# One unit order changed in a two-layer decoder trunk: split parts of the first step, t2 sums ahead of the low part, powers in pieces, forget weights through DRAM

## The chip, the cores and the metric

The kernel runs on one core of a Trainium2 chip. The metric is the device time of one execution in microseconds. TensorE is PE in the rows, its weight loads PEld; VectorE is DVE, ScalarE ACT, GpSimd POOL, SyncE SP.

## The reference

x is 512 x 2048, float32. Two layers follow each other, each `x = x + layer(x)`:

```python
# A: h = rms_norm(x, g); u, v, z = split(h @ w_in, 3)          w_in: 2048 x 12288
u = gelu(u); v = rms_norm(gelu(v), v_norm_g)
mixed = einsum('gts,bcsgd->bctgd', tril(w_s), v) + b_s       # 16 groups, chunks of 128
y = (u * mixed * silu(z)) @ w_out                            # w_out: 4096 x 2048
# B: q, k, v, z, f = split(h @ w_in, ...)                     w_in: 2048 x 8208, 16 heads of 128
q = rms_norm(q, q_norm_g); k = rms_norm(k, k_norm_g)         # per head
cum = cumsum(log_sigmoid(f + f_bias))
p = softmax(mask(q @ k.T * scale + cum[t] - cum[s]))
y = (p @ v * silu(z)) @ w_out                                # w_out: 2048 x 2048
```

## The kernel before

**Products.** Every float32 product is made of three matmuls: each operand is split into a high part (rounded to the type fp32r) and a low part (the rest), and high x high, high x low and low x high are summed (L1210 to L1212). The two input projections are made in 20 units, u = 0 to 19: units 0 to 3 make v of layer A, 4 to 11 make u and z of layer A, 12 to 19 make layer B's q, k (kind "qk": 12, 14, 16, 19) and v, z (kind "vz": 13, 15, 17, 18). The code's UB is 12 and VU is 4. A unit makes 512 rows of 1024 columns with 2 x 2 blocks and seven block products instead of eight, so that blocks of weights are first added and results are combined afterwards.

**Steps.** A unit has two phases (ph 0 and 1) of eight steps (k = 0 to 7, 256 rows of the weights each). In phase 0 of an ordinary unit TensorE makes four products per step (`first_half`: 24 matmuls of 512 columns, into the PSUM pairs pP, pX, pY, pR in this order), in phase 1 three (`second_half`: 18 matmuls, x2h and x2l). In units 0 and 12 ("first") it is three and four. A step g goes through:
- SyncE: `load_step`, two loads into raw (four buffers in layer A, three in layer B). A buffer is loaded again when the low part made from it is ready (`lo1_ready`). In phase 1 one of its quarters is the stored t2 sum.
- VectorE: `sums` adds weight blocks in place (L1642, phase 1 L1644); `sum_t2` (L1651) makes one more sum, t2, in two buffers by turns, which phase 1 of the same unit needs. It waits until the sum of two steps before has been stored.
- ScalarE: `high` (L725) waits until the step before last is done on TensorE, since u_hi has two buffers, and makes the high part. `store_t2` (L730) issues the store of the t2 sum of step k - 1; it stands behind `high(k)`. In the rows the tile t2 is named t, and its DRAM copy t_rows.
- VectorE: `low` (L1657) makes the low part, which releases TensorE's step.

**Between units.** When a unit ends, ScalarE copies pP into eU (`end_leave`, L811), and VectorE combines three times (`sums_end`: L1720, L1722, L1728; `c21_ready`, `c22_ready`, `c12_ready`). Step 0 of the next unit writes pP, pX, pY and pR again, and waits before pX for the first of these, before pY for the third. The order on VectorE is written by hand in the unit loops, one step ahead: sums(k+1), low(k), at k = 0 also sums_end, then sum_t2(k+1), then the step's share of the work on the unit before. That work is, at steps 1 to 4 on ScalarE: in units 1 to 4 `v_gate` (two GELUs L820 and two squares L826, of which the second waits for the first by `vsq_ready`), in units 5 to 11 `z_gate` (steps 2 and 3, four functions), in units 13, 15 and 17 `qk_square`, in the others of layer B `v_scale_b` and `z_tanh`. Unit 12 has its own, similar loop.

**q and k.** For each of four parts ScalarE squares (`qk_square`), VectorE sums (`qk_sum`, steps 2 to 5), then one `qk_mean` and one GpSimd power of 32 columns (`qk_power`, L572, exponent -1/2) serve all four, `qk_scale` scales the result and `qk_norm` applies it from step 6 on. The last q and k (unit 19) have this done during the output stage.

**Forget weights.** The 16 forget columns of B's weights (2048 x 16) are loaded by GpSimd in unit 14 in rows of 64 bytes (wf_raw), split by ScalarE in step 7 of its phase 0 (`wf_high`, L1062 and L1063), and used on TensorE in phase 1.

Between units 11 and 12 stands the output product of layer A (L1367 to L1369), and after unit 19 attention with the output product of layer B.

## Time and profile before

| | |
|---|---|
| median of 3 runs | 2358.54 us (2357.53 to 2359.57) |
| the profiled execution | 2359.33 us, span 2357.4 us |
| TensorE busy | 2277.1 us (97%) |
| VectorE busy | 1617.6 us (69%) |
| ScalarE busy | 1065.7 us (45%) |
| GpSimd busy | 144.8 us (6%) |
| granted TensorE clock, mean | 0.996 |

How to read it: busy time of TensorE is the union of its matmuls, whose ends are modelled, so short idling between them is partly hidden; the start times tell it better. A timeline row has the start (us from the start of the span), the duration, the engine, the line, the operation, out<-in with sizes, and in brackets the idle time before it and what ended it. ACTq rows are the issue of a DMA by ScalarE's queue. The granted clock is a share of 2.4 GHz.

### The profile page before, as it was taken

How to read it: one execution, taken by the hardware profiler on the slowest of the kernel's cores; microseconds unless marked ns; L12 is line 12 of the kernel's file. 1: busy time of each engine (PE TensorE's matmuls, PEld its weight loads, DVE VectorE, ACT ScalarE, POOL GpSimd, SP SyncE). 2: the span in 40 equal slices, each digit the busy share in tenths (PEclk: the TensorE clock that was granted, in tenths of full speed). 3: DMA queues.
4: the chain of work that ended last, by engine and by line, in shares of the span. 5: the costliest groups of instructions: out<-in, count | busy, mean ns of one | idle time of the engine just before them, and what ended most of it. 6: DMA issues, size and time to landing. Idle time of an engine off the chain costs nothing.

```text
span 2357.4 us, 26512 instructions
## 1 busy us (share of the span) xinstructions
PE 2277.1 (97%) x10413; PEld 1857.8 (79%) x10413; DVE 1617.6 (69%) x1676; ACT 1065.7 (45%) x1319; POOL 144.8 (6%) x197
## 2 busy tenths in 40 slices
PE   6999999999999999999999989999999999999999
PEld 5787788788788878878888867777777777778887
DVE  8778777877877777763222467875877777566665
ACT  5755545454544444552222534443454444344432
POOL 0011011000000000000000000110110100111000
PEclk9999999999999999999999999999999999999999
DMA  7678777776776777765444566695686687834333
GB/s 243 225 252 269 242 249 237 227 241 211 243 231 216 234 219 240 237 223 167 99 115 114 128 139 171 197 278 160 200 276 206 193 280 229 306 124 161 107 94 116
DMA packets 233084, 477.49 MB, mean 203 GB/s; under 512 B 19872, under 2 KB 26576, under 8 KB 231936
## 3 DMA queue, kind: packets, MB, share of 16 engines
q1 hardware_dynamic: 191056, 366.53, 51.6%
q0 software_dynamic: 18768, 67.28, 8.1%
q10 hardware_dynamic: 23136, 41.98, 4.8%
q8 instruction: 82, 1.34, 0.2%
q14 instruction: 42, 0.34, 0.0%
HBM read 393.90 MB, written 81.82 MB: 202 GB/s over the span
## 4 chain that ended last, share of the span: by engine, by line
PE 74%; DVE 11%; issue 6%; DMA 6%; ACT 2%; POOL 1%; SPq 0%; DVEq 0%; ACTq 0%; POOLq 0%
PE ps L1210 16%; PE ps L1212 15%; PE ps L1211 15%; PE ps L1368 5%; PE ps L1367 5%; PE ps L1369 5%; DVE u_lo L1657 4%; DMA t_rows<-t 3%; PE ps L1590 3%; PE ps L1592 2%; PE ps L1591 2%; ACT u_hi L725 2%; DVE raw L1642 2%; PE ps L1457 1%; PE ps L1513 1%
## 5 line engine op out<-in xcount | busy, mean ns | idle before, releaser
L725 ACT ACTIVATE u_hi<-raw 128x1536 fp32r<-128x1536 f32 (+1 forms) x320 | 544.7, 1702 | 800.4 <-PE ps L1212 767.7
L1657 DVE TENSOR_TENSOR u_lo<-raw,u_hi 128x1536 fp32r<-128x1536 f32 (+1 forms) x320 | 647.1, 2022 | 253.1 <-ACT u_hi L725 252.3
L1210 PE MATMUL ps<-u_hi,x1h 128*128 128x512 f32 x1280 | 511.1, 399 | 51.3 <-DVE u_lo L1657 45.5
L1211 PE MATMUL ps<-u_lo,x1h 128*128 128x512 f32 x1280 | 501.9, 392 | 0.0
L1212 PE MATMUL ps<-u_hi,x1l 128*128 128x512 f32 x1280 | 501.5, 392 | 0.0
L1210 PE MATMUL ps<-u_hi,x2h 128*128 128x512 f32 x960 | 380.2, 396 | 2.9 <-DVE u_lo L1657 2.3
L1212 PE MATMUL ps<-u_hi,x2l 128*128 128x512 f32 x960 | 374.6, 390 | 0.0
L1211 PE MATMUL ps<-u_lo,x2h 128*128 128x512 f32 x960 | 374.5, 390 | 0.0
L1210 PEld LDWEIGHTS ps<-u_hi,x1h 128*128 128x128 f32 x1280 | 242.1, 189 | 130.2 <-DVE u_lo L1657 67.5
L1212 PEld LDWEIGHTS ps<-u_hi,x1l 128*128 128x128 f32 x1280 | 242.1, 189 | 52.0
L1211 PEld LDWEIGHTS ps<-u_lo,x1h 128*128 128x128 f32 x1280 | 242.3, 189 | 47.9
L1851 DVE TENSOR_TENSOR w_lo<-w_raw,w_hi 128x512 fp32r<-128x512 f32 x128 | 88.2, 691 | 211.2 <-ACT w_hi L940 211.2
L1210 PEld LDWEIGHTS ps<-u_hi,x2h 128*128 128x128 f32 x960 | 180.6, 188 | 41.6 <-DVE u_lo L1657 5.1
L1642 DVE TENSOR_TENSOR raw<-raw 128x1024 f32<-128x1024 f32 x160 | 194.8, 1217 | 26.6 <-DMA raw<-in_b_w_in_dram 26.6
L1212 PEld LDWEIGHTS ps<-u_hi,x2l 128*128 128x128 f32 x960 | 180.6, 188 | 37.9
L1211 PEld LDWEIGHTS ps<-u_lo,x2h 128*128 128x128 f32 x960 | 180.8, 188 | 36.5
L1367 PE MATMUL ps<-w_hi,yhl 128*128 128x512 f32 x448 | 175.5, 392 | 0.0
L940 ACT ACTIVATE w_hi<-w_raw 128x512 fp32r<-128x512 f32 x128 | 80.4, 630 | 209.2 <-PE ps L1369 207.2
L1369 PE MATMUL ps<-w_hi,yhl 128*128 128x512 f32 x448 | 174.4, 389 | 0.0
L1368 PE MATMUL ps<-w_lo,yhl 128*128 128x512 f32 x448 | 174.3, 389 | 0.0
L1651 DVE TENSOR_TENSOR t<-raw 128x512 f32<-128x512 f32 x160 | 109.9, 687 | 48.8 <-DMA t_rows<-t 47.6
L1644 DVE TENSOR_TENSOR raw<-raw 128x512 f32<-128x512 f32 x160 | 111.4, 696 | 38.2 <-DMA raw<-t_rows 38.2
(232 smaller groups left out, 2426.4 us busy)
## 6 DMA issues: line engine op xcount, KB each, us to landing
raw<-in_a_w_in_dram SPq DMA_DIRECT2D x280, 512.0 KB, 4.4
raw<-in_b_w_in_dram SPq DMA_DIRECT2D x184, 512.0 KB, 4.8
t_rows<-t ACTq DMA_DIRECT2D x160, 256.0 KB, 4.8
raw<-t_rows SPq DMA_DIRECT2D x160, 256.0 KB, 4.7
w_raw<-in_a_w_out_dram SPq DMA_DIRECT2D x128, 256.0 KB, 2.9
w_raw<-in_b_w_out_dram SPq DMA_DIRECT2D x64, 256.0 KB, 2.8
vz<-vz_rows POOLq DMA_DIRECT2D x16, 512.0 KB, 5.5
t<-yT_rows SPq DMA_DIRECT2D x28, 256.0 KB, 3.6
```

Of the source, the lines that this page charges most:

```text
L725: act.activation(u_hi[:, u_of(g), 0:n, :], raw_of(g)[:, 0:n, :], ACT.Copy).then_inc(hi1_ready, 1)
L1210: pe.matmul(dst[:, t, :], a, u_hi[:, s, pos, :], start=first, stop=False, skip_group_check=more)
L1211: pe.matmul(dst[:, t, :], a, u_lo[:, s, pos, :], start=False, stop=False, skip_group_check=more)
L1212: mm = pe.matmul(dst[:, t, :], b, u_hi[:, s, pos, :], start=False, stop=last, skip_group_check=more)
L1367: pe.matmul(ps[S][:, t, :], a, w_hi[:, s, :], start=start, stop=False)
L1368: pe.matmul(ps[S][:, t, :], a, w_lo[:, s, :], start=False, stop=False)
L1369: mm = pe.matmul(ps[S][:, t, :], b, w_hi[:, s, :], start=False, stop=stop)
L1642: dve.tensor_tensor(m[:, 0:2, :], m[:, 0:2, :], m[:, 1:3, :], ALU.add).then_inc(t_ready, 1)
L1644: dve.tensor_tensor(m[:, 1, :], m[:, 3, :], m[:, 2, :], ALU.add).then_inc(t_ready, 1)
L1651: dve.tensor_tensor(t2[:, q % 2, :], raw_of(g)[:, 0, :], raw_of(g)[:, 2, :], ALU.add)\
L1657: dve.tensor_tensor(u_lo[:, u_of(g), 0:n, :], raw_of(g)[:, 0:n, :], u_hi[:, u_of(g), 0:n, :].bitcast(F32), ALU.subtract).then_inc(lo1_read ...
L1851: dve.tensor_tensor(w_lo[:, i % R, :], w_raw[:, i % R, :], w_hi[:, i % R, :].bitcast(F32), ALU.subtract).then_inc(lo_ready, 1)
```

## The change

Six things are changed.
1. **First step in halves.** In the first step of phase 0 of every unit but 0 and 12, `high` makes its 2048 columns in two instructions of 1024, and the new `low_halves` follows each with its low part; `lo1_ready` comes after the second.
2. **Order on VectorE.** sum_t2(k+1) stands ahead of the low part of step k, right behind sums(k+1). At k = 0, low(1) follows sums_end directly; the sums of step 2 come behind it.
3. **Order on TensorE.** At step 0 of units 2 to 11 and 14 to 19 the product into pR comes before the one into pY.
4. **Stores.** `store_t2` of step k - 1 stands ahead of `high(k)` on ScalarE, in unit 12 too.
5. **Powers.** qk_mean, the power and the scaling are done for each of the four parts (8 columns) as soon as its sum is there; the scaling is part of qk_norm.
6. **Forget weights.** GpSimd copies them DRAM to DRAM into wf_rows ahead of the loads of the gains, when the last v loads of layer A are issued; unit 14 loads them from there in rows of 1024 bytes.

```diff
@@ kernel, tiles @@
+    wf_dram = nc.dram_tensor("wf_rows", [P, KC * H], F32).ap()
...
-        qkms = small("qkms", [P, NT, 2, HG])
-        qkr = small("qkr", [P, NT, 2, HG, 1])
+        qkms = small("qkms", [P, 4, 2 * HG])
+        qkr = small("qkr", [P, 4, 2, HG, 1])
@@ GpSimd @@
+            pool.dma_start(wf_dram.rearrange("p (k h) -> p k h", h=H), b_f).then_inc(consts_loaded, 16)
             for i, of in enumerate((b_q_norm_g, b_k_norm_g)):
...
             def qk_power(n):
-                pool.wait_ge(qkms_ready, n + 1)
-                power(qkr[:, :, :, :, 0].rearrange("p t n h -> p (t n h)"),
-                      qkms[:, :, :, :].rearrange("p t n h -> p (t n h)"), 8 * NT).then_inc(qkr_ready, 1)
+                for c in range(4):
+                    i = QK_ORDER[c]
+                    pool.wait_ge(qkms_ready, 4 * n + c + 1)
+                    power(qkr[:, i, :, :, 0].rearrange("p t h -> p (t h)"), qkms[:, i, :], 2 * HG).then_inc(qkr_ready, 1)
...
                 if b == 2:
-                    pool.dma_start(wf_raw[:, :].rearrange("p (k h) -> p k h", h=H), b_f).then_inc(wf_loaded, 16)
+                    pool.wait_ge(consts_loaded, 64)
+                    pool.dma_start(wf_raw[:, :], wf_dram).then_inc(consts_loaded, 16)
@@ ScalarE, high @@
-                act.activation(u_hi[:, u_of(g), 0:n, :], raw_of(g)[:, 0:n, :], ACT.Copy).then_inc(hi1_ready, 1)
+                if ph == 0 and k == 0 and not first(u):
+                    act.activation(u_hi[:, u_of(g), 0:2, :], raw_of(g)[:, 0:2, :], ACT.Copy).then_inc(hi1_half, 1)
+                    act.activation(u_hi[:, u_of(g), 2:4, :], raw_of(g)[:, 2:4, :], ACT.Copy).then_inc(hi1_ready, 1)
+                else:
+                    act.activation(u_hi[:, u_of(g), 0:n, :], raw_of(g)[:, 0:n, :], ACT.Copy).then_inc(hi1_ready, 1)
@@ ScalarE, both loops over units @@
+                        if ph == 0 and k > 0:
+                            store_t2(u, k - 1)
+                        elif ph == 1 and k == 0:
+                            store_t2(u, KP - 1)
                         high(u, ph, k)
                         if ph == 0:
-                            if k > 0:
-                                store_t2(u, k - 1)
                             if k == 0:
                                 end_leave(u - 1)
@@ ScalarE, unit 12 @@
             for k in range(KP):
+                store_t2(UB, k)
                 if k + 1 < KP:
                     high(UB, 0, k + 1)
                 else:
                     x_high2(KP)
                     high(UB, 1, 0)
-                store_t2(UB, k)
@@ TensorE, first_half @@
+                if one and u > 0 and not first(u) and not first(u - 1):
+                    wait_pR(u)
+                    product(pR, *x1(k, 3), g, 3, one, end)
+                    pe.wait_ge(c12_ready, u)
+                    product(pY, *x1(k, 1), g, 1, one, end).then_inc(step_done, 1)
+                    return
@@ VectorE @@
+            def low_halves(u):
+                g = step_of(u, 0, 0)
+                for i, (done, count) in enumerate(((hi1_half, halves_before(u) + 1), (hi1_ready, g + 1))):
+                    r = slice(2 * i, 2 * i + 2)
+                    dve.wait_ge(done, count)
+                    ins = dve.tensor_tensor(u_lo[:, u_of(g), r, :], raw_of(g)[:, r, :],
+                                            u_hi[:, u_of(g), r, :].bitcast(F32), ALU.subtract)
+                ins.then_inc(lo1_ready, 1)
@@ VectorE, both loops over units, phase 0 @@
                     if k + 1 < KP:
                         sums(u, 0, k + 1)
+                        sum_t2(u, k + 1)
                     else:
                         sums(u, 1, 0)
-                    low(u, 0, k)
                     if k == 0:
+                        low_halves(u)
                         sums_end(u - 1)
-                    if k + 1 < KP:
-                        sum_t2(u, k + 1)
-                    if k == 0:
                         if u == 1:
                             sum_11(0)
+                        low(u, 0, 1)
+                    elif k > 1:
+                        low(u, 0, k)
@@ VectorE, q and k @@
                         if 2 <= k <= 5:
                             qk_sum(n, u - 1, QK_ORDER[k - 2])
-                        if k == 5:
-                            qk_mean(n)
+                            qk_mean(n, QK_ORDER[k - 2])
                         elif k == 6:
-                            qk_scale(n)
                             qk_norm(n, u - 1, QK_ORDER[0])
...
             def qk_norm(n, u, i):
...
+                dve.wait_ge(qkr_ready, c)
+                r = qkr[:, i, :, :, 0]
+                dve.tensor_tensor(r, r, rstd[:, t0:t0 + 2, :].broadcast_to([P, 2, HG]), ALU.mult).then_inc(qkr_scaled, 1)
+                dve.wait_ge(qkr_scaled, c)
```

VectorE at the start of unit 3, before, from the sums of step 1 to the low part of step 2 (raw is the loaded and summed weights, ps0 and ps1 PSUM):

```order
L1642 TENSOR_TENSOR raw_55<-raw_55 128x1024
L1657 TENSOR_TENSOR u_lo_57<-raw_55,u_hi_56 128x2048
L1720 TENSOR_TENSOR cA_61<-eU_60,ps0 128x1024
L1722 SCALAR_TENSOR_TENSOR e57_59<-e57_59,eU_60 128x1024
L1728 SCALAR_TENSOR_TENSOR eU_60<-eU_60,ps1 128x1024
L1651 TENSOR_TENSOR t2_68<-raw_55 128x512
L1642 TENSOR_TENSOR raw_55<-raw_55 128x1024
L1657 TENSOR_TENSOR u_lo_57<-raw_55,u_hi_56 128x2048
L1651 TENSOR_TENSOR t2_68<-raw_55 128x512
L1642 TENSOR_TENSOR raw_55<-raw_55 128x1024
L1657 TENSOR_TENSOR u_lo_57<-raw_55,u_hi_56 128x2048
```

And after:

```order
L1662 TENSOR_TENSOR raw_55<-raw_55 128x1024
L1671 TENSOR_TENSOR t2_68<-raw_55 128x512
L1679 TENSOR_TENSOR u_lo_57<-raw_55,u_hi_56 128x1024 x2
L1749 TENSOR_TENSOR cA_61<-eU_60,ps0 128x1024
L1751 SCALAR_TENSOR_TENSOR e57_59<-e57_59,eU_60 128x1024
L1757 SCALAR_TENSOR_TENSOR eU_60<-eU_60,ps1 128x1024
L1686 TENSOR_TENSOR u_lo_57<-raw_55,u_hi_56 128x2048
L1662 TENSOR_TENSOR raw_55<-raw_55 128x1024
L1671 TENSOR_TENSOR t2_68<-raw_55 128x512
L1662 TENSOR_TENSOR raw_55<-raw_55 128x1024
L1671 TENSOR_TENSOR t2_68<-raw_55 128x512
L1686 TENSOR_TENSOR u_lo_57<-raw_55,u_hi_56 128x2048
```

The t2 sum of step 1 now stands ahead of the low part of step 0, which is two instructions; the low part of step 1 directly follows the three combining operations, and both sums of step 2 have moved behind it.

ScalarE from the second to the third step of unit 3, before (the DMA is the store of a t2 sum, e1 and cA are results of the unit before):

```order
L725 ACTIVATE u_hi_56<-raw_55 128x2048
L730 DMA t2_rows<-t2_68 128x512
L820 ACTIVATE e1_58<-e1_58,rstd_a_114 128x512 x2
L826 ACTIVATE junk_v_66,vsq_116<-e1_58 128x512 x2
L725 ACTIVATE u_hi_56<-raw_55 128x2048
L730 DMA t2_rows<-t2_68 128x512
L820 ACTIVATE cA_61<-cA_61,rstd_a_114 128x512 x2
L826 ACTIVATE junk_v_66,vsq_116<-cA_61 128x512 x2
L725 ACTIVATE u_hi_56<-raw_55 128x2048
```

And after:

```order
L742 DMA t2_rows<-t2_68 128x512
L737 ACTIVATE u_hi_56<-raw_55 128x2048
L832 ACTIVATE e1_58<-e1_58,rstd_a_114 128x512 x2
L838 ACTIVATE junk_v_66,vsq_116<-e1_58 128x512 x2
L742 DMA t2_rows<-t2_68 128x512
L737 ACTIVATE u_hi_56<-raw_55 128x2048
L832 ACTIVATE cA_61<-cA_61,rstd_a_114 128x512 x2
L838 ACTIVATE junk_v_66,vsq_116<-cA_61 128x512 x2
L742 DMA t2_rows<-t2_68 128x512
```

The store that followed each high part now precedes it, and so stands behind the two GELUs and two squares of the step before.

## Rows read from the trace of the kernel before

**Rows 1.** The page, costliest groups: busy us, mean ns | idle before, releaser.
```profile
L1210 PE MATMUL ps<-u_hi,x1h 128*128 128x512 f32 x1280 | 511.1, 399 | 51.3 <-DVE u_lo L1657 45.5
```

**Rows 2.** Timeline of TensorE, 269.9 to 278.4 us: start of unit 3.
```profile
270.64 0.50 PE L1210 MATMUL ps<-u_hi,x1h 128*128 128x512 f32 x1 [0.32 <-DVE u_lo L1657]
270.98 0.39 PE L1211 MATMUL ps<-u_lo,x1h 128*128 128x512 f32 x1
271.21 0.40 PE L1212 MATMUL ps<-u_hi,x1l 128*128 128x512 f32 x1
...
274.03 0.50 PE L1210 MATMUL ps<-u_hi,x1h 128*128 128x512 f32 x1 [0.38 <-DVE eU L1728]
...
277.97 0.50 PE L1210 MATMUL ps<-u_hi,x1h 128*128 128x512 f32 x1 [0.90 <-DVE u_lo L1657]
```

**Rows 3.** Timeline of all engines, 762 to 770.6 us: start of unit 9.
```profile
764.32 1.90 ACT L725 ACTIVATE u_hi<-raw 128x2048 fp32r<-128x2048 f32 x1
...
770.13 0.50 PE L1210 MATMUL ps<-u_hi,x1h 128*128 128x512 f32 x1 [0.93 <-DVE u_lo L1657]
```

**Rows 4.** Timeline of VectorE, 266 to 278.2 us: start of unit 3.
```profile
268.29 2.29 DVE L1657 TENSOR_TENSOR u_lo<-raw,u_hi 128x2048 fp32r<-128x2048 f32 x1 [1.01 <-ACT u_hi L725]
...
273.90 0.68 DVE L1651 TENSOR_TENSOR t<-raw 128x512 f32<-128x512 f32 x1
274.50 1.22 DVE L1642 TENSOR_TENSOR raw<-raw 128x1024 f32<-128x1024 f32 x1
275.63 2.28 DVE L1657 TENSOR_TENSOR u_lo<-raw,u_hi 128x2048 fp32r<-128x2048 f32 x1
```

**Rows 5.** Timeline of ScalarE, 266 to 278.2 us.
```profile
266.34 1.92 ACT L725 ACTIVATE u_hi<-raw 128x2048 fp32r<-128x2048 f32 x1 [2.59 <-PE ps L1212]
```

**Rows 6.** Timeline of ScalarE, 209.5 to 216 us: step 4 of unit 2.
```profile
209.99 0.33 ACTq L730 DMA_DIRECT2D t_rows<-t  x1
...
213.81 0.63 ACT L826 ACTIVATE junk_v<-e 128x512 f32<-128x512 f32 x1
```

**Rows 7.** Timeline of VectorE, 213.9 to 222 us: the t2 sum of step 5.
```profile
215.00 0.69 DVE L1651 TENSOR_TENSOR t<-raw 128x512 f32<-128x512 f32 x1 [0.80 <-DMA t_rows<-t]
```

**Rows 8.** Timeline of ScalarE, 1592 to 1596 us: unit 14, forget weights.
```profile
1593.27 0.42 ACT L1062 ACTIVATE wf_hi<-wf_raw 128x256 fp32r<-128x256 f32 x1 [5.30 <-DMA wf_raw<-in_b_w_in_dram]
1593.37 0.33 ACTq L730 DMA_DIRECT2D t_rows<-t  x1
...
1593.79 1.47 ACT L725 ACTIVATE u_hi<-raw 128x1536 fp32r<-128x1536 f32 x1
```

**Rows 9.** Timeline of all engines, 1743.8 to 1756.9 us: unit 16.
```profile
1743.90 0.33 ACTq L730 DMA_DIRECT2D t_rows<-t  x1
...
1752.39 0.69 DVE L1651 TENSOR_TENSOR t<-raw 128x512 f32<-128x512 f32 x1 [4.19 <-DMA t_rows<-t]
...
1756.48 0.50 PE L1210 MATMUL ps<-u_hi,x1h 128*128 128x512 f32 x1 [1.82 <-DVE u_lo L1657]
```

**Rows 10.** Timeline of all engines, 1408.6 to 1412.4 us: unit 12.
```profile
1408.66 0.69 DVE L1651 TENSOR_TENSOR t<-raw 128x512 f32<-128x512 f32 x1 [3.25 <-DMA t_rows<-t]
...
1412.21 0.64 PE L1210 MATMUL ps<-u_hi,x1h 128*128 128x512 f32 x1 [2.33 <-DVE u_lo L1657]
```

**Rows 11.** Sums over a stretch of unit 12: busy time, PEclk, DMA share, GB/s.
```profile
1412.30:1416.00 3.70, 3.70 (x10) 2.92 (x11) 3.60 (x4) 1.05 (x3) 0.00 (x0) 0.54 0.65 126
```

**Rows 12.** Timeline of all engines, 1684.7 to 1685 us: unit 15.
```profile
1678.44 6.36 POOL L572 TENSOR_TENSOR qkr<-qkms,mhalf 128x32 f32<-128x32 f32 x1 [21.23 <-DVE qkms L1953]
...
1684.83 0.19 DVE L1959 TENSOR_TENSOR qkr<-qkr,rstd 128x32 f32<-128x32 f32 x1 [2.49 <-POOL qkr L572]
```

**Rows 13.** Line L572, the powers: duration ns min/median/max, first and last start.
```profile
L572 POOL TENSOR_TENSOR vrstd<-vms,mhalf x1: 1468/1468/1468, 389.7 to 389.7; 128x4 f32<-128x4 f32 x1
```

**Rows 14.** Timeline of VectorE, 1650.5 to 1660 us: unit 15.
```profile
1653.94 0.67 DVE L2001 TENSOR_TENSOR f_rows<-f_rows 16x512 f32<-16x512 f32 x1
...
1656.33 1.19 DVE L1642 TENSOR_TENSOR raw<-raw 128x1024 f32<-128x1024 f32 x1
```

More of the change, by code:

```diff
@@ L1114, in _ @@
                     for k in range(KP):
+                        if ph == 0 and k > 0:
+                            store_t2(u, k - 1)
+                        elif ph == 1 and k == 0:
+                            store_t2(u, KP - 1)
                         high(u, ph, k)
                         if ph == 0:
-                            if k > 0:
-                                store_t2(u, k - 1)
                             if k == 0:
@@ L2060, in _ @@
                         sums(u, 0, k + 1)
+                        sum_t2(u, k + 1)
                     else:
                         sums(u, 1, 0)
-                    low(u, 0, k)
                     if k == 0:
+                        low_halves(u)
                         sums_end(u - 1)
-                    if k + 1 < KP:
-                        sum_t2(u, k + 1)
-                    if k == 0 and u == UB + 1:
-                        sum_11(UB)
+                        if u == UB + 1:
+                            sum_11(UB)
+                        low(u, 0, 1)
+                    elif k > 1:
+                        low(u, 0, k)
                     if turns:
```

48 lines of the change are left out of this document (21 added, 27 removed).

## The prediction

> **What bounds the kernel now.** I read the page first: of the span, TensorE is idle for some 80 us, and nearly all of it stands before one line, the first matmul of a step, with VectorE's low part named as what ended it in most cases [rows 1]. A timeline of TensorE at the start of unit 3 shows what such idling costs in time [rows 2]. Consecutive matmuls start 0.227 us apart. Three waits stand there: 0.32, 0.38 and 0.90 us of idle. The time lost is more than the idle: twelve matmuls lie between the starts at 274.03 and 277.97, 2.72 us of work in 3.94, and since the wait at 274.03 also slows its second matmul (0.34 instead of 0.23), a wait costs its idle plus about 0.27. So this start loses 0.59, 0.65 and 1.17, together 2.4 us.
>
> The pattern repeats at the start of each unit. Seven starts (units 2 to 5, 15, 17, 19) look like this one. Nine (6 to 11, 14, 16, 18) lose about 1.6, mostly before the second step, as at 770.13 [rows 3]; unit 10 loses 1.65 more, to a store. The two that follow a unit of four products (1, 13) lose 2.2. Sum: 16.8 + 14.4 + 1.65 + 4.4 = 37.3 us.
>
> Why the second step is late is in VectorE's rows [rows 4]: from 268.29 it never rests, and does the low part of step 0 (2.29), three combining operations, the t2 sum (0.60 from start to start), the sums of step 2 (1.13), and only then the low part of step 1.
>
> **The start of a unit.** Let a be the start of the last step of unit 2, 18 matmuls or 4.08 us long; ScalarE's high part begins at a + 0.26 [rows 5]. New: the high part in two pieces of 1024 columns. A row of 1024 on VectorE takes 1.22, 1.13 from start to start [rows 4], and a ScalarE piece about 1.06 by the slope between its 1536 and 2048 forms. High pieces end at 1.32 and 2.28, low pieces at 2.57 and 3.69: before 4.08, so the first wait (0.59) is gone. The three combining operations end at 7.08; TensorE now does pR before pY, and asks for the last of them at 4.08 + 4.08 = 8.16: the 0.65 is gone. Low part 1 follows at once and ends at 9.29; TensorE wants it at 9.52: the 1.17 is gone. What was taken out comes back before step 2: two sums and two t2 sums now stand between low part 1 and low part 2, 2 x 1.13 + 2 x 0.60 + 2.2 = 5.66 us from end to end against a step of 5.44. In units 2 to 5, 1 and 13 the margin covers that. In 6 to 11 ScalarE's high part 1 starts only at 764.32 [rows 3], low part 1 ends 0.05 late and low part 2 another 0.2, with two restarts 0.5 each. In 14, 16, 17, 18, 19 raw data arrive late (three buffers instead of four), and the t2 sum now stands ahead of the low pieces: 0.6 more there, 1.0 left for three and 1.45 for two. In unit 15 high part 1 is held by the forget gate's functions, so all 2.4 stay; unit 10's store stays (1.6). Left: 3.0 + 1.6 + 3.0 + 2.9 + 2.4 = 12.9, a gain of **24.4**.
>
> **The t2 sum ahead of the low part.** This adds a wait. The sum of step k+1 overwrites the buffer stored at step k-1, so low part k is now queued behind that transfer. ScalarE issues the store ahead of high part k instead of behind it, but behind whatever extra work step k-1 has. In units 1 to 4 that is two GELUs and two squares, where the second square waits for the first: it starts 3.85 us after the high part [rows 6], and the store can't leave earlier. It lands 5.0 us later by the rows at 209.99 and 215.00 [rows 6, 7]; others took 5.4, I take 5.2. Then 0.60 and 2.34 for t2 sum and low part: 0.26 + 3.85 + 5.2 + 2.94 = 12.25 after the start of step k-2, against two steps of 10.88. The lack, 1.37 and 0.11 for the restart, is met at steps 2 and 5 (after a wait the next step has room). 4 x 2 x 1.48 = **11.8 lost**.
>
> Elsewhere the extra operations have no such wait between them. Does the store leave before they run? The row at 1593.37 says so: a store that follows wf_hi, wfn_hi and high part in program order left when the high part had 0.4 us to go before its start [rows 8]. Two operations were pending there; a gate of units 5 to 11 has four. If two were the most, the store would leave about 2.55 after the high part: 0.26 + 2.55 + 5.2 + 2.94 = 10.95, a lack of 0.07. I count no loss outside units 1 to 4. The Trainium skill (Advanced Engine Details and Errata, "Engine Queue Depths") gives ScalarE a queue of 8, and Perfetto Trace Analysis, "Per-instruction lifecycle", says that the sequencer fetches on once an instruction is pushed to the wait queue. By that rule the store leaves at once behind four operations too, and even the 0.07 goes; the sum stays as it is.
>
> On ScalarE the store now stands ahead of high part k and could hold it, but the sum that it asks for was made before low part k - 1, a step earlier; SyncE, which reloads the stored sums in the second phase, is only served sooner.
>
> The store one step earlier also removes waits at steps 3 to 7: the worst, from 1743.90 to 1752.39, 8.5 us, cost 1.99 at 1756.48 [rows 9] and then about 1.7 at the lower clock; leaving 5.4 us sooner it should leave 0.4 of that. One of 1.8 in unit 17 and some twelve small ones (2.6 + 0.4 together) bring it to 8.1: **gain 8.1**.
>
> **First step of the B layer (unit 12).** Its order on VectorE stays; only the store moves ahead. The t2 sum at 1408.66 waited 3.25 for a store issued at 1399.75, and TensorE 2.33 before 1412.21 [rows 10]. The store's sum was ready by 1395.8, and ScalarE free at 1396.7, so it leaves 3 us sooner. What is late next is the low part before 1409.5, which is on time. 2.5 lost and, since the granted clock in the next 3.7 us was 0.54, between the levels of 1.2 and 2.4 GHz and nearly at the lower [rows 11], 1.8 more: **gain 4.3**. That clock fell after an idle of 2.33; the stretch does not fall if the idle goes.
>
> **Powers.** One power of 32 columns takes 6.36, and VectorE stands 2.49 for it [rows 12]; TensorE loses 1.8 in each of units 13, 15, 17. A row of 4 columns takes 1.47 [rows 13]. In between, 8 columns take about 2.2 (range 1.5 to 2.5). Each piece is asked for when its own sum is done, four steps before its use, so no wait is left even at 6.36 a piece. Cost on VectorE: three more means and scalings of 0.1 to 0.2 each, a step then holds some 5.3 of 5.44. **Gain 5.8.** The last power, in the output stage, only starts sooner.
>
> **Forget weights.** The load of 64-byte rows kept ScalarE waiting 5.30, and high part at 1593.79 was late [rows 8]; unit 14 lost 1.5 in its last two steps. Now a copy DRAM to DRAM is issued near 1041 us in GpSimd's queue, behind the v loads and beside the y loads, where TensorE already waits once for 2.3. It carries the same 2048 short rows. The cost there is between nothing and the 5.30 of the old wait; I take 1.5. **Sum 0.** The Trainium skill (DMA: Bandwidth & Descriptors, "Why small descriptors are slow") puts the penalty on short pieces to or from HBM, so by it the copy pays again what the load did; the place, not the price, is changed.
>
> **Two losses.** In unit 15 the forget gate's sums take 2.4 us of VectorE just after low part 1 [rows 14]: with 5.66 that is 8.1 against 5.44, a wait of 2.7 before step 2 where 0.73 was: **2.0 lost**. In units 13 to 19 the raw loads, now with 0.6 less room before a low part, will be felt: the nearest row is the late t2 sum of 4.19 [rows 9], the other end nothing; with seven units I take **4.0 lost** (0 to 12).
>
> **Sum.** -24.4 + 11.8 - 8.1 - 4.3 - 5.8 + 0 + 2.0 + 4.0 = -24.8 on the profiled 2359.33, which is 0.8 over the median 2358.54. That gives 2334.5, and 2333.7 against the median: **2334 us**.
>
> **Rivals.** *The raw loads become the bound in the B layer.* The three buffers leave it no room: the 4.0 becomes 12 and the starts of units 14 to 19 give nothing (4.5 less). For: VectorE filled to 5.3 of 5.44 us. Against: most loads land in time now. 2334 + 12.5 = 2347. Chance 0.17.
> *The late stores of units 1 to 4 don't bind* because the store leaves before the second square or lands faster, and starts keep no remainder: -11.8 and some -3: 2319. For: the early issue of [rows 8]. Against: that square has a wait of its own. Chance 0.18.
> *Stores are held everywhere*, the slower one. If a store leaves only when the last extra operation starts, it goes 2.5 us after the high part in units 13 to 19 and 3.8 in 5 to 11; the lack is 1.4 twice in seven units at a landing of 6.5 (between 5.0 and 8.5), and 1.4 once in seven at 5.2: 20 and 10 lost, 2334 + 30 = 2364. It decides once such losses pass 25 us. Against: [rows 8]. Chance 0.06.
> *The moves only shift the wait* to step 2 of every unit, and the DRAM copy costs its 5.3: 2358, chance 0.06.
>
> **How the numbers follow.** The forecast has 0.50, over 2324 to 2343; the rivals have the 0.17, 0.18, 0.06 and 0.06 above, and 0.03 is left for what I don't see. The range 2319 to 2350 takes in the faster rival and most of the raw-load one, and leaves out about 0.17. A measurement can tell about 0.2%, 4.7 us, from no change. Faster by more: 0.50 + 0.18 + 0.17 + 0.02 = 0.87. Within: 0.06, with 0.01 of the rest, 0.07. Slower: 0.06.
>
> **What would show it.** Right: no wait before steps 0 and 1 of units 2 to 5; a t2 sum ended by its store, and TensorE waiting over 1 us, at steps 2 and 5 of units 1 to 4; stores of other units issued within 0.3 us of the high part; powers near 2.2 us with nobody waiting. Wrong: stores issued late in the gate units; VectorE ended by raw loads all over the B layer; a longer wait than 2.3 near 1050 us; TensorE's idle total not down by 15 us or more.

## The result and the profile after

The changed kernel takes 2347.7 us (median, 2346.57 to 2349.95), the kernel before 2358.03 us (2353.75 to 2360.64); the ratio is 0.9952, 95% interval 0.9942 to 0.9963. It is faster by 0.5%, clear of the 0.2% that can be told, and slower by 13.7 us than the 2334 forecast. That lies inside the stated range of 2319 to 2350, near its slow end, but the gain is less than half of the one forecast. The profiled execution spans 2344.7 us against 2357.4, 12.7 us less. I read it in the order of the prediction.

The page, costliest groups, answers to [rows 1]: busy us, mean ns | idle before, releaser. Behind it is the view of TensorE's waits: us in total, times, longest.

```profile
L1224 PE MATMUL ps<-u_hi,x1h 128*128 128x512 f32 x1280 | 509.6, 398 | 36.6 <-DVE u_lo L1686 32.0
```
```profile
PE ps L1224 <- DVE u_lo L1686: 34.1, 41, 3.0
...
PE ps L1341 <- ACT cA L869: 7.2, 1, 7.2
```

The idle before TensorE's first product fell from 51.3 to 36.6 us, but a wait for another line, L1341, is now 7.2 us long. TensorE idles 70.8 us in all (2344.7 - 2273.9) instead of 80.3; I had called less than 15 us of fall a sign of error.

**Start of a unit.** VectorE in unit 3, 268 to 284 us, ScalarE's first high piece, and TensorE's one wait there. The rows answer to [rows 2] and [rows 4].

```profile
269.11 0.70 DVE L1671 TENSOR_TENSOR t<-raw 128x512 f32<-128x512 f32 x1
269.72 2.35 DVE L1679 TENSOR_TENSOR u_lo<-raw,u_hi 128x1024 fp32r<-128x1024 f32 x2
...
274.25 1.22 DVE L1757 SCALAR_TENSOR_TENSOR eU<-eU,ps 128x1024 f32<-128x1024 f32 x1
275.39 2.28 DVE L1686 TENSOR_TENSOR u_lo<-raw,u_hi 128x2048 fp32r<-128x2048 f32 x1
277.59 1.22 DVE L1662 TENSOR_TENSOR raw<-raw 128x1024 f32<-128x1024 f32 x1
278.84 0.69 DVE L1671 TENSOR_TENSOR t<-raw 128x512 f32<-128x512 f32 x1
279.45 1.22 DVE L1662 TENSOR_TENSOR raw<-raw 128x1024 f32<-128x1024 f32 x1
280.70 0.69 DVE L1671 TENSOR_TENSOR t<-raw 128x512 f32<-128x512 f32 x1
281.31 2.29 DVE L1686 TENSOR_TENSOR u_lo<-raw,u_hi 128x2048 fp32r<-128x2048 f32 x1
```
```profile
268.14 1.06 ACT L734 ACTIVATE u_hi<-raw 128x1024 fp32r<-128x1024 f32 x1 [2.59 <-PE ps L1226]
```
```profile
283.65 0.50 PE L1224 MATMUL ps<-u_hi,x1h 128*128 128x512 f32 x1 [0.20 <-DVE u_lo L1686]
```

The three waits of [rows 2] are no longer in TensorE's rows as idle. The first high piece ends at 269.20, but the low pieces start only at 269.72, behind the t2 sum that now stands ahead of them. Low part 1 starts at 275.39, right behind the last combining operation. But between its end, 277.67, and the start of low part 2, 281.31, stand two raw sums and two t2 sums, and VectorE never rests: a new wait before step 2, at 283.65.

**The forget weights' copy.** Timelines near 1031 to 1048 us: GpSimd's queue, SyncE's, ScalarE and TensorE; then the line view of the y loads with their landing times, and the sums over 1048 to 1052 us (busy time by engine, PEclk, DMA share, GB/s).

```profile
1031.97 1.17 POOL L628 DMA_DIRECT2D wf_rows<-in_b_w_in_dram  x1
```
```profile
1031.84 0.33 SPq L485 DMA_DIRECT2D t<-yT_rows  x1
```
```profile
1041.69 0.63 ACT L882 ACTIVATE yhl<-t 128x512 fp32r<-128x512 f32 x1 [5.89 <-DMA t<-yT_rows]
```
```profile
1048.15 3.49 PE L1341 MATMUL ps<-cA,ws_t 128*128 128x256 f32 x8 [7.19 <-ACT cA L869]
```
```profile
DMA to landing us min/median/max: 2.5/3.2/9.8
```
```profile
1048.00:1052.00 4.00, 3.85 (x11) 3.16 (x12) 2.11 (x4) 3.68 (x9) 0.00 (x0) 0.59 0.89 264
```

The y load at 1031.84 was issued 0.13 us before the copy and lands 9.8 us later (7.2 at worst in the kernel before); ScalarE waits 5.89 for it, and TensorE stands 7.19 before 1048.15 where it stood 2.27 in the kernel before. In the 4 us behind, its granted clock is 0.59, near the lower of its two levels of 1.2 and 2.4 GHz.

**Raw loads in the B layer.** VectorE's waits of units 13 to 19, before and after: us in total, times, longest.

```profile
DVE raw L1642 <- DMA raw<-in_b_w_in_dram: 23.3, 14, 2.8
DVE t L1651 <- DMA t_rows<-t: 22.6, 18, 4.2
...
DVE qkr L1959 <- POOL qkr L572: 7.4, 3, 2.5
```
```profile
DVE raw L1662 <- DMA raw<-in_b_w_in_dram: 38.0, 22, 3.3
```

The 22.6 us for stores and the 7.4 us for powers are gone; the waits for raw loads grew from 23.3 to 38.0. One of them, in unit 16, by VectorE and TensorE:

```profile
1737.00 1.23 DVE L1662 TENSOR_TENSOR raw<-raw 128x1024 f32<-128x1024 f32 x1 [2.85 <-DMA raw<-in_b_w_in_dram]
1738.26 0.69 DVE L1671 TENSOR_TENSOR t<-raw 128x512 f32<-128x512 f32 x1
1738.87 2.29 DVE L1686 TENSOR_TENSOR u_lo<-raw,u_hi 128x2048 fp32r<-128x2048 f32 x1
```
```profile
1741.22 0.50 PE L1224 MATMUL ps<-u_hi,x1h 128*128 128x512 f32 x1 [1.27 <-DVE u_lo L1686]
```

**Late stores and powers.** Unit 2, ScalarE's queue and VectorE, which answer to [rows 6, 7]; then the line view of the powers (ns min/median/max), which answers to [rows 12].

```profile
214.41 0.33 ACTq L742 DMA_DIRECT2D t_rows<-t  x1
```
```profile
219.41 0.69 DVE L1671 TENSOR_TENSOR t<-raw 128x512 f32<-128x512 f32 x1 [2.04 <-DMA t_rows<-t]
```
```profile
L577 POOL TENSOR_TENSOR qkr<-qkms,mhalf x16: 1636/2540/2562, 1473.5 to 2103.7; 128x8 f32<-128x8 f32 x16
```

**The ledger.** For each step of each unit I took from TensorE's timeline how much more than 0.227 us lies between the starts of consecutive matmuls, and summed it (us). The rows below the first two are the experiments of the next section. Each row is one profiled execution, which can differ from the kernel's median: that of both_orders was the slowest of five (2352.85 against 2348.58), those of starts_before and raw_half_B were the slowest of four, those of t2_behind_starts and one_power the fastest. "Steps 0 to 2" are the starts; A is units 1 to 11, B units 13 to 19. The last column is the distance between starts at the wait for ScalarE near 1048 us.

| kernel | span | steps 0-2, A | steps 0-2, B | steps 3-7, A | steps 3-7, B | unit 12 | near 1048 |
|---|---|---|---|---|---|---|---|
| before | 2357.4 | 23.3 | 15.3 | 1.5 | 14.7 | 12.7 | 2.7 |
| after | 2344.7 | 12.0 | 12.8 | 3.5 | 11.3 | 9.6 | 7.6 |
| t2_behind | 2328.2 | 6.0 | 12.5 | 0.0 | 4.4 | 10.3 | 7.3 |
| wf_later | 2338.4 | 12.9 | 13.0 | 4.3 | 7.9 | 10.7 | 3.6 |
| wf_load | 2338.1 | 12.1 | 12.5 | 3.6 | 9.5 | 10.4 | 3.2 |
| wf_long | 2338.4 | 11.9 | 12.5 | 5.0 | 10.0 | 10.2 | 3.6 |
| raw_half_B | 2332.5 | 11.4 | 8.8 | 3.6 | 1.2 | 10.5 | 8.4 |
| one_power | 2345.8 | 12.6 | 13.3 | 3.8 | 11.2 | 9.6 | 6.4 |
| starts_before | 2350.1 | 14.0 | 14.3 | 4.5 | 8.9 | 10.0 | 8.0 |
| t2_behind_starts | 2335.4 | 15.9 | 12.3 | 0.0 | 4.0 | 9.3 | 7.7 |
| both_orders | 2350.9 | 5.9 | 11.2 | 7.2 | 21.0 | 9.8 | 5.8 |
| only_store | 2347.6 | 23.6 | 15.4 | 0.0 | 7.2 | 10.4 | 3.2 |
| best1 | 2324.1 | 5.8 | 8.2 | 0.0 | 9.1 | 9.3 | 3.8 |
| best2 | 2323.1 | 5.4 | 7.2 | 0.0 | 9.7 | 9.4 | 3.8 |

The ledger closes: steps 0 to 2 gained 13.8, steps 3 to 7 gained 1.4, unit 12 gained 3.1, and near 1048 us 4.9 went in idle and about 1.5 more because the clock fell behind it (the eight short matmuls start 0.43 apart instead of 0.22); 0.8 came back in the second phase of unit 14. Together 12.7 less, and the spans differ by 12.7.

### The profile page after: what moved, and what is told of

Read it like the earlier page. It is cut to its first block, busy times and chain, and to the rows that moved or that the text cites. A ratio compares the mean times of both kernels' runs of the same rounds, so it can differ in the third digit from the quotient of the medians.

```text
span 2344.7 us, 26585 instructions
## 1 busy us (share of the span) xinstructions
PE 2273.9 (97%) x10413; PEld 1859.3 (79%) x10413; DVE 1631.0 (70%) x1718; ACT 1066.8 (45%) x1337; POOL 156.1 (7%) x210
## 4 chain that ended last, share of the span: by engine, by line
PE 69%; DVE 13%; DMA 8%; issue 7%; ACT 3%; SPq 0%; ACTq 0%; POOL 0%; DVEq 0%; POOLq 0%
PE ps L1224 14%; PE ps L1226 14%; PE ps L1225 14%; DVE u_lo L1686 6%; PE ps L1387 5%; PE ps L1388 5%; PE ps L1389 5%; DMA raw<-in_b_w_in_dram 4%; DVE raw L1662 3%; PE ps L1610 2%; PE ps L1612 2%; PE ps L1611 2%; DMA raw<-t_rows 1%; PE ps L1533 1%; PE ps L1477 1%
## 5 line engine op out<-in xcount | busy, mean ns | idle before, releaser
L737 ACT ACTIVATE u_hi<-raw 128x1536 fp32r<-128x1536 f32 (+1 forms) x302 | 510.3, 1690 | 737.5 <-PE ps L1226 661.1
L1686 DVE TENSOR_TENSOR u_lo<-raw,u_hi 128x1536 fp32r<-128x1536 f32 (+1 forms) x302 | 606.2, 2007 | 241.8 <-ACT u_hi L737 241.0
L1224 PE MATMUL ps<-u_hi,x1h 128*128 128x512 f32 x1280 | 509.6, 398 | 36.6 <-DVE u_lo L1686 32.0
```

Source lines behind the costliest of these rows:

```text
L737: act.activation(u_hi[:, u_of(g), 0:n, :], raw_of(g)[:, 0:n, :], ACT.Copy).then_inc(hi1_ready, 1)
L1224: pe.matmul(dst[:, t, :], a, u_hi[:, s, pos, :], start=first, stop=False, skip_group_check=more)
L1686: dve.tensor_tensor(u_lo[:, u_of(g), 0:n, :], raw_of(g)[:, 0:n, :], u_hi[:, u_of(g), 0:n, :].bitcast(F32), ALU.subtract).then_inc(lo1_read ...
```

## Experiments

My theory after the first look: three things took the expected gain. VectorE's t2 sum ahead of the low part leaves its row too full at the start of each unit and takes 0.6 us of room from the raw loads; the copy of the forget weights starves TensorE once; and the stores of units 1 to 4 are late. The rivals were that the order of the t2 sum is itself what removed the store waits, and that the y loads met the v loads at another moment for reasons of timing alone.

Each ratio below is taken to the kernel before as it ran beside that experiment; since its own median went from 2358.0 to 2361.6 us between them, experiments are best compared by their ratios. The changed kernel has 0.9952.

**t2_behind: the t2 sum back behind the low part.** In both loops over units (shown without a switch that is always on). In step 0 it now stands between the low pieces and the combining operations; in the kernel before it stood behind both:

```diff
                     if k + 1 < KP:
                         sums(u, 0, k + 1)
-                        sum_t2(u, k + 1)
...
                     if k == 0:
                         low_halves(u)
+                        sum_t2(u, k + 1)
                         sums_end(u - 1)
...
                     elif k > 1:
                         low(u, 0, k)
+                    if 0 < k and k + 1 < KP:
+                        sum_t2(u, k + 1)
```

> The changed kernel, but the t2 sum of step k + 1 stands behind the low part of step k again, in every unit; the store stays ahead of the high part. Theory (VectorE's 0.6 us ahead of a low part is what costs): the wait of about 0.46 before step 2 goes in 18 units (8 us), the late stores of units 1 to 4 are no longer asked for in time (5.5 us of waits at step 2 of unit 1 and step 5 of units 2 to 4 go), and each of some ten waits for raw loads in units 14 to 19 shrinks by 0.6 (5 us): 2347.7 - 18.5 = 2329 us, and the t2 sum waits less than 3 us for stores in units 13 to 19. Rival (the order of the t2 sum was what removed the store waits): the t2 sum waits for its store again in units 13 to 19 (22.9 us of idle before), some 9 us of TensorE waits come back there and the time is about 2347 us or more.

Measured: 2329.64 us (2328.18 to 2330.78), ratio to the kernel before 0.9873, interval 0.9858 to 0.9888. VectorE's waits of units 13 to 19, whole view up to the third line:

```profile
DVE u_lo L1686 <- ACT u_hi L737: 58.5, 51, 6.7
DVE raw L1662 <- DMA raw<-in_b_w_in_dram: 35.1, 22, 3.3
DVE raw L1664 <- DMA raw<-t_rows: 20.5, 24, 2.8
```

The t2 sum no longer appears as a waiter at all: the store one step earlier on ScalarE suffices, and the rival is out. The ledger shows where the 18 us went (16.5 in the profiled executions): steps 0 to 2 of A 12.0 to 6.0, steps 3 to 7 of A 3.5 to 0.0 (no late store binds), steps 3 to 7 of B 11.3 to 4.4. So one part of the change, put back, is worth more than the whole change brought.

**wf_later and wf_load: the copy elsewhere, or none.** wf_later issues the copy behind the first store of x2; wf_load has the strided load of before:

```diff
-            pool.dma_start(wf_dram.rearrange("p (k h) -> p k h", h=H), b_f).then_inc(consts_loaded, 16)
...
                 pool.dma_start(x2_dram[f, :, :, :], acc[f][:, :, :]).then_inc(x2_stored[f], 16)
+                if f == 0:
+                    pool.dma_start(wf_dram.rearrange("p (k h) -> p k h", h=H), b_f).then_inc(consts_loaded, 16)
```

> The changed kernel, but the copy of the forget weights from DRAM to DRAM is issued behind the first store of x2 instead of beside the y loads. Theory (the copy delays one y load from 7.2 to 9.8 us and starves TensorE): TensorE's wait near 1048 us falls from 7.2 back to about 2.3 and its clock stays up there: 2347.7 - 6.6 = 2341 us. Rival (the y loads now meet the v loads at another moment because the units before are shorter, and the copy does not matter): wait near 1048 still over 6 us, 2348 us.

> The changed kernel with the forget weights loaded in one strided load as before the change, without a copy. Theory: the wait near 1048 us falls to about 2.3 (6.6 us back), and 1.7 us return at the end of unit 14: 2343 us. Rival (not the copy but the meeting of v and y loads): 2347.7 + 1.7 = 2349 us.

Measured: wf_later 2340.28 us (ratio 0.992, 0.9905 to 0.9934), wf_load 2340.3 us (0.9922, 0.9905 to 0.9938). In wf_later TensorE's wait is short and the clock behind it stays up:

```profile
1045.17 1.97 PE L1342 MATMUL ps<-cA,ws_t 128*128 128x256 f32 x8 [3.22 <-ACT cA L870]
```

Eight matmuls take 1.97 us there and took 3.49 in the row at 1048.15 above. The copy is the cause, not the meeting of v and y loads. In wf_load ScalarE waits 4.2 us for the strided load again, but the 1.7 us that were expected back in unit 14 are not there: TensorE loses nothing at step 7 of its first phase and nothing at the start of its second.

**wf_long: as many bytes in long rows.** It copies other columns of the same weights, so this kernel is without the forget gate's own weights.

```diff
-            pool.dma_start(wf_dram.rearrange("p (k h) -> p k h", h=H), b_f).then_inc(consts_loaded, 16)
+            pool.dma_start(wf_dram, b_w_in[0][0:P, 4 * D - KC * H:4 * D]).then_inc(consts_loaded, 16)
```

> The changed kernel, but the copy at the same place brings 128 rows of 1 KB from the weights' last columns instead of 2048 rows of 64 bytes (the forget gate's weights are so replaced by others). Theory (the short rows hold the DMA engines): TensorE's wait near 1048 us falls from 7.2 to about 2.5, 2341 us. Rival (any transfer in GpSimd's queue at that place delays the y load, bytes and rows do not matter): the wait stays over 6 us, 2347 us.

Measured: 2340.75 us (0.9921, 0.9904 to 0.9937).

```profile
DMA to landing us min/median/max: 6.3/6.3/6.3
```
```profile
1045.11 1.97 PE L1341 MATMUL ps<-cA,ws_t 128*128 128x256 f32 x8 [3.20 <-ACT cA L869]
```

The 128 KB in rows of 1 KB land in 6.3 us, in rows of 64 bytes in 7.8, and TensorE waits 3.20 instead of 7.19, as in wf_later without any copy there (3.22). The place costs nothing that shows, the short rows cost 4 us of idle at that place.

**raw_half_B: a quarter of the raw bytes of the first phase less, units 13 to 19.**

```diff
-                        sp.dma_start(slot[:, 0:4:3, :], k2).then_inc(loaded, 16)
+                        if u > UB:
+                            sp.dma_start(slot[:, 0:4:3, 0:FB // 2], k2[:, :, 0:FB // 2]).then_inc(loaded, 16)
+                        else:
+                            sp.dma_start(slot[:, 0:4:3, :], k2).then_inc(loaded, 16)
```

> The changed kernel, but in units 13 to 19 each first-phase step loads only half of the columns of its second pair of blocks, so a quarter of its bytes is left out. Theory (raw loads end the waits there): VectorE's idle before the raw sums of the first phase falls from 38 us to under 15, TensorE's waits at steps 0 and 3 to 6 of units 14 to 19 (14 us) mostly go: 2336 us. Rival (VectorE's filled row or the stores of sums end them): no more than 3 us less, 2345 us.

Measured: 2332.66 us (0.9883, 0.9868 to 0.9898), 15 us less than the changed kernel, 16 by the ratios.

```profile
DVE raw L1665 <- DMA raw<-in_b_w_in_dram: 20.2, 17, 2.5
```

VectorE still idles 20 us for these loads, more than the 15 I allowed, but TensorE's loss at steps 3 to 7 of B falls from 11.3 to 1.2 and at steps 0 to 2 by 4.0. What is left is idle with room behind it, and VectorE's idle for the reloads of t2 sums stayed (21.2 against 21.9). The raw loads bound steps 3 to 7 of the B layer.

**starts_before and t2_behind_starts: halves and TensorE's order undone**, once in the changed kernel and once in t2_behind:

```diff
-                if ph == 0 and k == 0 and not first(u):
-                    act.activation(u_hi[:, u_of(g), 0:2, :], raw_of(g)[:, 0:2, :], ACT.Copy).then_inc(hi1_half, 1)
-                    act.activation(u_hi[:, u_of(g), 2:4, :], raw_of(g)[:, 2:4, :], ACT.Copy).then_inc(hi1_ready, 1)
-                else:
-                    act.activation(u_hi[:, u_of(g), 0:n, :], raw_of(g)[:, 0:n, :], ACT.Copy).then_inc(hi1_ready, 1)
+                act.activation(u_hi[:, u_of(g), 0:n, :], raw_of(g)[:, 0:n, :], ACT.Copy).then_inc(hi1_ready, 1)
...
-                if one and u > 0 and not first(u) and not first(u - 1):
-                    wait_pR(u)
-                    product(pR, *x1(k, 3), g, 3, one, end)
-                    pe.wait_ge(c12_ready, u)
-                    product(pY, *x1(k, 1), g, 1, one, end).then_inc(step_done, 1)
-                    return
...
-                        low_halves(u)
+                        low(u, 0, 0)
```

> The changed kernel with two parts undone: the high part of a unit's first step is one instruction again, and TensorE does pY before pR. Theory (the wait before step 2 is set by VectorE's row alone, so what is lost before it is partly swallowed): the waits at step 0 return (0.97 us in seven units, 0.43 in nine, 10.7 together), but the wait of 0.46 before step 2 shrinks by as much, so that only about 0.5 in seven units is left: 2347.7 + 3.6 = 2351 us. Rival (the losses add, as my prediction summed them): 2347.7 + 10.7 = 2358 us.

> The same two parts undone in the kernel whose t2 sum stands behind the low part (2329.6 us), where no wait before step 2 is left to swallow them. Theory: 0.7 us in seven units and 0.3 in nine come back: 2329.6 + 7.6 = 2337 us, about twice what the same edit costs with the t2 sum ahead. Rival (these parts are worth the same wherever the t2 sum stands): 2329.6 plus what starts_before loses against 2347.7.

Measured: starts_before 2349.66 us, ratio 0.9946 (0.993 to 0.9963); the changed kernel has 0.9952. t2_behind_starts 2341.55 us, 0.9916 (0.9901 to 0.9931), against 0.9873 of t2_behind: 10 us. By the ratios the same edit is worth -1.4 us, which the intervals tell neither from nothing nor from the 3.6 expected, where VectorE's row sets the wait before step 2, and 10 us (7.6 expected) where it doesn't (the profiled spans differ by 7.2). In the ledger the first costs 2.0 at steps 0 to 2 of A, the second 9.9; in units 2 to 4 the loss before step 0 rises from 0.28 to 1.24 in starts_before, while that before step 2 falls from about 0.45 to nothing. In B the second pair shows no difference (12.5 and 12.3), which I had not expected.

**one_power: one power of 32 columns again.**

```diff
-                for c in range(4):
-                    i = QK_ORDER[c]
-                    pool.wait_ge(qkms_ready, 4 * n + c + 1)
-                    power(qkr[:, i, :, :, 0].rearrange("p t h -> p (t h)"), qkms[:, i, :], 2 * HG).then_inc(qkr_ready, 1)
+                pool.wait_ge(qkms_ready, 4 * n + 4)
+                power(qkr[:, :, :, :, 0].rearrange("p i t h -> p (i t h)"),
+                      qkms[:, :, :].rearrange("p i h -> p (i h)"), 8 * NT).then_inc(qkr_ready, 1)
...
-                dve.wait_ge(qkr_ready, c)
+                dve.wait_ge(qkr_ready, n + 1)
```

> The changed kernel with one power of 32 columns instead of four of 8. Theory: VectorE stands some 2.5 us for it in units 13, 15 and 17 and TensorE loses 1.8 to 2.0 there: 2347.7 + 5.7 = 2353.4 us. Rival (the t2 sum's order gives VectorE another margin at step 7, or a raw load ends last there anyway): under 2 us, 2349 us.

Measured: 2350.08 us, ratio 0.9955 (0.994 to 0.997): 0.7 us above the changed kernel by the ratios, which can't be told from nothing, but well from 5.7. VectorE's waits of units 13 to 19:

```profile
DVE qkr L1991 <- POOL qkr L577: 2.6, 2, 2.4
```

VectorE stands 2.6 us for the one power, not 7.4, and TensorE loses 1.0 at a step 7, where I expected 5.7. The rival's time was right, and the rows show how: the power starts 28.6 and 29.1 us after the start of units 13 and 17, where it started after 31.7 and 33.0 in the kernel before, and VectorE hardly waits for it there. Which of the other parts makes the mean ready sooner this run does not separate. In unit 15 it starts at 33.6, and that is where the wait is left.

**only_store: the kernel before with ScalarE's new order alone**, in the units of both layers and in unit 12:

```diff
+                        if ph == 0 and k > 0:
+                            store_t2(u, k - 1)
+                        elif ph == 1 and k == 0:
+                            store_t2(u, KP - 1)
                         high(u, ph, k)
-                            if k > 0:
-                                store_t2(u, k - 1)
```

> The kernel before with one part of the change alone: on ScalarE the store of a t2 sum stands ahead of the next high part. The t2 sum still follows the low part, and the power is one of 32 columns. Theory: the t2 sum's 22.6 us of idle for stores in units 13 to 19 falls below 3; with it go the small waits of units 2 to 7 (1.5 us), those of units 16 to 19 (some 5), part of the waits for the power, since its mean is made sooner (3 of 5.7 us), and 2.5 us in unit 12: 2358 - 12 = 2346 us. Rival (as my prediction summed it, the power's waits stay): 2358 - 8.1 - 2.5 = 2347.5 with the power's 7.4 us of idle on VectorE unchanged. Second rival (raw loads end last instead): 2355 us.

Measured: 2350.55 us (0.9958, 0.9945 to 0.997), 9.9 us less than the kernel before, 2348.1 on the scale of 2358.

```profile
DVE raw L1644 <- DMA raw<-in_b_w_in_dram: 38.6, 26, 4.0
...
DVE qkr L1961 <- POOL qkr L572: 6.2, 3, 2.5
```

The t2 sum's waits for stores are gone, as in the changed kernel, so it is ScalarE's order that removes them. The time lies close to the first rival's (2347.5). So ScalarE's order alone brings nearly all of the 11 us that the whole change brings. Raw loads take over here too (38.6 us of idle), but TensorE's loss at steps 3 to 7 of B is 7.2, of which 2.5 stands at step 7 before the power: 4.7 for raw loads, as in t2_behind (4.4), against 11.3 with the t2 sum ahead. The power's idle on VectorE hardly fell (6.2), yet TensorE loses 2.5 for it instead of 5.7.

**both_orders: t2_behind with the store behind the high part again**, in the loops over units, not in unit 12.

```diff
-                        if ph == 0 and k > 0:
-                            store_t2(u, k - 1)
-                        elif ph == 1 and k == 0:
-                            store_t2(u, KP - 1)
                         high(u, ph, k)
+                        if ph == 0 and k > 0:
+                            store_t2(u, k - 1)
+                        elif ph == 1 and k == 0:
+                            store_t2(u, KP - 1)
```

> Both orders undone: the t2 sum behind the low part and the store behind the high part, all else as changed. Against the kernel with the t2 sum alone put back (2329.6 us) this shows what the store one step earlier is worth by itself. Theory (the waits for stores of the kernel before, 8.1 us in units 2 to 19, come back): 2338 us, and the t2 sum of units 13 to 19 idles about 20 us for stores. Rival (raw loads end last there in any case): under 3 us more, 2332 us.

Measured: 2348.58 us (0.9945, 0.9928 to 0.9962), 17 us more than t2_behind by the ratios, twice the 8.1 expected.

```profile
DVE t L1671 <- DMA t_rows<-t: 28.4, 17, 4.5
```

The store a step earlier is worth more in the new order than in the old one: 17 us here, 9.9 in only_store. The losses stand at steps 3 to 7, 7.2 us in A where the kernel before lost 1.5, with the t2 sum waiting for its store. That VectorE reaches the store's landing sooner because the starts are repaired is my reading; no run tests it. VectorE's idle for raw loads falls at the same time, from 35.1 to 19.3.

**best1 and best2: the edits that paid, together.** best1 is t2_behind with the copy of wf_later. best2 also moves the forget gate's functions and sums of unit 15 one step on:

```diff
-                            if b == 3 and k == 0:
+                            if b == 3 and k == 1:
                                 forget_log()
...
-                    if b == 3 and k == 1:
+                    if b == 3 and k == 2:
                         forget_sums()
```

> The two edits that paid, together: the t2 sum behind the low part and the copy of the forget weights behind the first store of x2. Theory (they act in different places, so they add): 2329.6 - 7.4 = 2322 us, ratio to the kernel before 0.985 or lower. Rival (the shorter units bring the v and y loads to meet near 1048 us whatever the copy does): 2329 us.

> As best1, and in unit 15 the forget gate's functions on ScalarE stand behind the high part of step 2 and its sums on VectorE behind the low part of step 2. Theory: high part 1 of unit 15 is not held any more (2.2 us of the wait before step 1 goes), the 2.4 us of sums are paid once before step 3 instead of step 2: 2 us less than best1, 2320 us. Rival (the loss only moves on by a step): the same as best1.

Measured: best1 2325.16 us (0.9853, 0.9835 to 0.987), best2 2322.96 us (0.9842, 0.9822 to 0.9861). By its ratio best1 gains 35 us, three times the 11 of the change as made. It stands 3 us over the sum of the two edits, which the intervals don't tell from nothing; in its profile unit 14 loses 3.7 at step 7, where ScalarE waits 3.2 us for the load of the forget weights, which landed after 8.7 us (7.0 in wf_later, where nothing is lost). best2 isn't told from it: unit 15 loses 4.5 in steps 0 to 2 of best1, and 1.3 there plus 3.7 at step 3 in best2. The loss moved on by one step.

## Why the prediction was wrong

Sign and mechanisms of most parts were right; the size was not: 24.8 forecast, 10.3 on the medians, 12.7 in the profiled executions. Each term against the ledger:

| term | forecast | in the trace |
|---|---|---|
| starts, with unit 15's forget sums | -22.4 | -15.8 |
| late stores, units 1 to 4 | +11.8 | +5.5 |
| earlier stores and raw loads, steps 3 to 7 | -4.1 | +1.7 |
| powers | -5.8 | -5.7 |
| unit 12 | -4.3 | -3.1 |
| forget weights | 0 | +4.7 |
| sum | -24.8 | -12.7 |

(Starts: 38.6 to 24.8 at steps 0 to 2, less the 2.0 of a late store in unit 1. Steps 3 to 7: 16.2 less 5.7 of powers and 0.9 of forget weights is 9.6 before; 14.8 less 3.5 of late stores is 11.3 after. Forget weights: 4.9 of idle and 1.5 of clock near 1048 us, less 1.7 in unit 14, which the prediction had put down to them.)

**Starts, a step that failed.** "In units 2 to 5, 1 and 13 the margin covers that." It doesn't: units 2 to 5 and 13 lose 0.3 to 0.5 before step 2, as at 283.65. Two terms of the working were too small. It let the low pieces follow the high pieces and counted the t2 sum ahead of them only in the B layer; in unit 3 they stand 0.52 behind it (269.20 to 269.72), so they end 4.19 after the last step's start (269.72 + 2.35, the step began at 267.88), not 3.69. And the row between low part 1 and low part 2 takes 5.93 (277.67 to 283.60), not 5.66, since a raw sum followed by a t2 sum takes 1.25 from start to start and not 1.13. The two together are more than the margin of the working, and TensorE had come 0.20 before the end of low part 2. Another 0.28 and 0.11 are left before steps 0 and 1. Together 0.86 in each of units 2 to 5, where nothing was to be left. Unit 1 keeps 1.4 at steps 0 and 1, with a fourth combining operation ahead of its low part 1. In units 6 to 11 it is 0.54 each, as forecast, but for unit 10. With the t2 sum behind, t2_behind has no wait before step 2 in any unit of A.

**Earlier stores and raw loads, the second.** I took 8.1 off for stores and put 4.0 on for raw loads with a range up to 12. The 4.0 is what they cost with the t2 sum behind (4.4 and 4.7); with it ahead they cost 11.3 at steps 3 to 7, as the first rival said (12). That its 2347 us is also what was measured is in part chance, since the next two terms err against each other. The step that failed is the price of the t2 sum between a raw load and the low part, not the credit for the stores: with the t2 sum behind, steps 3 to 7 fall from 9.6 to 4.4, more than the 4.1 forecast.

**Forget weights, the third.** The copy was priced at 1.5, in a range up to the old load's 5.30. It cost 4.9 of idle and 1.5 of clock, beyond that range's end. The 1.5 was read from unit 14, and not from a wait for the forget weights: the first of its two losses is over at 1592.01, before ScalarE's wait ends at 1593.27, and before the second, at 1598.24, the low part stood behind a sum that waited for the reload of a t2 sum, in the kernel before:

```profile
1595.82 0.69 DVE L1644 TENSOR_TENSOR raw<-raw 128x512 f32<-128x512 f32 x1 [3.87 <-DMA raw<-t_rows]
```

wf_load keeps the strided load and loses nothing there. Whether the short rows slowed that reload is not tested. Near 1048 us a y load runs beside the copy, and TensorE stands behind the y load with no room. The sign named for it, a longer wait than 2.3 near 1050 us, is there. The Trainium skill (DMA: Bandwidth & Descriptors, "Why small descriptors are slow (HBM only)") holds that short pieces to or from HBM carry a fixed price each; the traces agree, with 7.8 us to land against 6.3 for as many bytes in rows of 1 KB.

**Late stores, more than twice too large.** Steps 2 and 5 of units 1 to 4 were to lose 1.48 each. Step 5 lost 1.33, 1.08 and 1.06 in units 2 to 4, with a landing of 5.0 instead of 5.2 (rows at 214.41 and 219.41), and nothing in unit 1. Step 2 of units 2 to 4 lost no more than unit 5, which has no such store (0.42 to 0.47 all four): there the store has landed before VectorE's row comes to the t2 sum. In unit 1, with a table load on ScalarE, it lost 2.0. This error of 6.3 hid part of the others, and that is luck.

**Stores elsewhere: right.** In unit 7 the store of step 3 leaves at 605.08, 1.7 us before the first of the four gate operations that stand ahead of it in program order:

```profile
604.94 1.92 ACT L737 ACTIVATE u_hi<-raw 128x2048 fp32r<-128x2048 f32 x1 [0.36 <-PE ps L1226]
605.08 0.33 ACTq L742 DMA_DIRECT2D t_rows<-t  x1
606.77 1.32 ACT L854 ACTIVATE y<-cA,hrstd_a 128x512 f32<-128x512 f32 x2
```

The Trainium skill (Advanced Engine Details and Errata, "Engine Queue Depths") gives ScalarE a queue of 8, and the row agrees for four pending operations. The rival of stores held everywhere is out.

**Powers: the term right, the cause shared.** A piece takes 2.54 in the median (2.2 taken) and nobody waits for it. But one_power shows that one power of 32 columns would now cost TensorE 1.0 in a profile, and only_store that the store's order alone takes 3.2 of the 5.7. The two terms overlapped in what they removed.

**Unit 12** gained 4.8 at steps 3 to 7, where 4.3 was forecast, but behind the wait at step 2 that both kernels have (3.0 us of idle in each) the starts stayed 0.43 apart, as at the lower clock, for some 14 matmuls instead of 8, which gives 1.3 back. In wf_later, whose unit 12 is the same, it was 8 again, and kernels alike there lose 9.6 to 10.7 in all, so this 1.3 is not the change's.

In B the halves and TensorE's order do act: t2_behind loses 7.4 at steps 0 and 1 and t2_behind_starts 10.2. But before step 2 it is 5.0 against 2.1, where in t2_behind the sums of units 14 and 18 wait 1.96 and 1.38 us for raw loads, so the total is the same (12.5 and 12.3).

Not settled: what the halves and TensorE's order are worth each, since both runs undo them together, and how much of the spread of the raw loads' cost there (7.9 to 11.3 in kernels alike in that part) is chance.

## What to carry over

When a wait is credited to a change, look what arrives next at the same place; two waits that stand there together are removed or kept together, so their gains don't add. An operation that nobody is waiting for does not belong ahead of one that is on the path, even at 0.6 us, and an engine's row of a whole step should be added up against the step wherever the order is touched. A transfer out of the way on its own queue can still delay the loads beside it: price it by who loads there. And where several parts are changed at once, try each alone: here ScalarE's order alone brought nearly the whole gain, and another part took away more than that.
